# Down weights on a DMA queue of their own in a 32-expert decoder layer

### What is the reference?

```
logits = x2 @ w_router + b_router            # 32 experts
gates  = softmax(top 4 of logits)
for each expert e, on the tokens that chose it:
    hgu  = xblk @ w_gu[e] + b_gu[e]          # 1024 x 2048 weights, 8 MB
    gate = min(hgu[:, :1024], 7);  up = clip(hgu[:, 1024:], -7, 7)
    act  = gate * sigmoid(1.702 * gate) * (up + 1)
    y   += gates * (act @ w_down[e] + b_down[e])   # 1024 x 1024 weights, 4 MB
```

### Which lines change?

- SP starts gate-up weights only, in the experts' order, each chunk as soon as its places are free. The loops still stand, but no down stands in them. Down 0 (started before the first item) and the last expert's down stay on SP.
- ACT starts the down weights of experts 1 to 30, in `high`: it waits for the first half of the down before to be used, starts half 0 of the next expert's, waits for the second half, starts half 1, and then copies `y_high`.
- The first expert's gather is split: blocks 0 to 3 go to PSUM bank 5, blocks 4 to 7 to bank 4, each half has its own semaphore, DVE scales each half by itself, and gate-up 0 starts with the first half. The three filling products are gone, and two counting products move a little later (their PSUM bank is 6 instead of 4).

```diff
-RANK_BANKS = (6, 4, 0)
+RANK_BANKS = (6, 6, 0)
+FIRST_BANKS = (5, 4)
...
-            def item_down(i, e):
-                for h in range(2):
-                    sp.wait_ge(down_used, 4 * i + (2 * h - 2))
-                    load_down(e, h, True)
...
                 item_gu(i + 2, e2, 1)
-                item_down(i, i)
                 item_gu(i + 3, e3, 0)
-                item_down(i + 1, e1)
...
                 item_gu(i + 1, e1, 0)
-                item_down(i, i)
                 item_gu(i + 2, e2, 1)
-                item_down(i + 1, e1)
...
-            def high(i, gate=slot_gate, bank=4):
-                act.wait_ge(down_used, 4 * i + 4)
+            def high(i, gate=slot_gate, bank=4, e_next=None):
+                for h in range(2):
+                    act.wait_ge(down_used, 4 * i + (2 * h + 2))
+                    if e_next is not None:
+                        load_down(e_next, h)
...
             for k in range(KT):
-                last = mm(PS[:, 5, SLOTS * k:SLOTS * k + SLOTS], by_row(P, 1, k), pick_first[:], start=False,
-                          stop=(k == KT - 1))
-            last.then_inc(gathered, 1)
-            fill(FILL[1])
+                last = mm(first_rows(k), by_row(P, 1, k), pick_first[:], start=False, stop=(k % CH == CH - 1))
+                if k % CH == CH - 1:
+                    last.then_inc((first_gathered, gathered)[k // CH], 1)
...
-            keep_gathered(1)
+            for h, (wait, signal) in enumerate(((first_gathered, first_half_ready), (gathered, xg_ready))):
+                ks = slice(CH * h, CH * h + CH)
+                v.wait_ge(wait, 1)
+                tt(XgT[:, ks, :], PS[:, FIRST_BANKS[h], 0:CH * SLOTS].rearrange("p (k s) -> p k s", k=CH),
+                   g_ffn_cols[:, ks].unsqueeze(2).to_broadcast([P, CH, SLOTS]), ALU.mult).then_inc(signal, 1)
+            v.wait_ge(counted, 1)
```

More of the change, by code:

```diff
@@ L311, in build @@
         twice_ready = sem("twice_ready")
+        first_gathered = sem("first_gathered")
+        first_half_ready = sem("first_half_ready")
         gathered = sem("gathered")
@@ L410, in load_gu, with load_down @@
                              src).then_inc(gu_landed[CH * parity + m], 16)
-            def load_down(e, h, dynamic):
+            def load_down(e, h):
                 rows = slice(HALF * h, HALF * h + HALF)
-                src = w_down[0, bass.ds(e, 1), rows, :].rearrange("a (p j) n -> (a p) (j n)", j=CH) \
-                    if dynamic else w_down[0, e, rows, :].rearrange("(p j) n -> p (j n)", j=CH)
+                src = w_down[0, e, rows, :].rearrange("(p j) n -> p (j n)", j=CH)
                 sp.dma_start(down_ring[:, CH * h:CH * h + CH, :].rearrange("p j n -> p (j n)"), src
@@ L436, in _ @@
             sp.wait_ge(wo_split, 2)
-            load_down(0, 1, False)
+            load_down(0, 1)
             sp.wait_ge(wo_done, 3)
-            load_down(0, 0, False)
+            load_down(0, 0)
             for j in range(2):
@@ L511, in _ @@
                         before = sp.snap(r * E + 2 * pair + (E - 1))
-                        item_down(before, e_before)
                         item_gu(before + 1, e0, 0)
-                        item_down(before + 1, e0)
                         item_gu(before + 2, e1, 1)
@@ L775, in back, with load_down @@
                 nc.scalar.activation(gate[:], PS[:, bank, NT * P:NT * P + 1], ACT.Copy).then_inc(spread_ready, 1)
-            def high(i, gate=slot_gate, bank=4):
-                act.wait_ge(down_used, 4 * i + 4)
+            def load_down(e, h):
+                rows = slice(HALF * h, HALF * h + HALF)
+                act.dma_start(down_ring[:, CH * h:CH * h + CH, :].rearrange("p j n -> p (j n)"),
+                              w_down[0, bass.ds(e, 1), rows, :].rearrange("a (p j) n -> (a p) (j n)", j=CH)
+                              ).then_inc(down_landed[h], 16)
+            def high(i, gate=slot_gate, bank=4, e_next=None):
[3 more added lines that the diff above has]
+                        load_down(e_next, h)
                 act.wait_ge(spread_ready, 2 * i + 2)
@@ L794, in keep_gate, with item @@
                     back(before)
-            def item(i, before):
+            def item(i, before, e):
                 keep_gate(i, False, before)
-                high(before)
+                high(before, e_next=e)
             act.wait_ge(tails_turned, 1)
@@ L815, in _ @@
             act.wait_ge(stored, 16 * 6)
-            item(1, 0)
+            item(1, 0, 1)
             act.wait_ge(more_ready, 1)
@@ L819, in _ @@
             with act.Fori(0, more * E + (E - 3)) as m:
-                item(m + 2, m + 1)
+                item(m + 2, m + 1, (m + 2) % E)
             last, before = more * E + (E - 1), more * E + (E - 2)
@@ L1043, in _ @@
             count(0, below_small[:], 0, False, True).then_inc(ranks, 1)
-            count(1, ones[:], 2, True, False)
-            count(1, ones[:], 0, False, False)
             pe.wait_ge(pick_early, 1)
@@ L1051, in _, with first_rows, gather_parts @@
             route_rows(1, range(4, 8))
-            def gather_parts(k, parts, first, final):
+            def first_rows(k):
+                return PS[:, FIRST_BANKS[k // CH], SLOTS * (k % CH):SLOTS * (k % CH) + SLOTS]
+            def gather_parts(k, parts, first, final, rows=None):
                 m, q = divmod(k, 2)
                 for n, (part, t) in enumerate(parts):
-                    last = mm(PS[:, 5, SLOTS * k:SLOTS * k + SLOTS],
+                    last = mm(rows if rows is not None else PS[:, 5, SLOTS * k:SLOTS * k + SLOTS],
                               XP[:, part, 2 * P * m:2 * P * m + 2 * P].rearrange("t (p r) -> t r p", r=2)[:, q, :],
@@ L1063, in _ @@
             for k in range(KT):
-                gather_parts(k, ((0, 0), (2, 0), (4, 0), (6, 2)), k == 0, False)
+                gather_parts(k, ((0, 0), (2, 0), (4, 0), (6, 2)), k % CH == 0, False, first_rows(k))
             pe.wait_ge(mask_ready, 3)
+            count(1, ones[:], 2, True, False)
+            count(1, ones[:], 0, False, False)
             count(1, below_small[:], 1, False, True).then_inc(ranks, 1)
@@ L1110, in gate_up @@
             def gate_up(i, u, landed, two_before, bias=None):
-                pe.wait_ge(xg_ready, i + 1)
+                by_halves = type(i) is int and i == 0
+                pe.wait_ge(*((first_half_ready, 1) if by_halves else (xg_ready, i + 1)))
                 for k in range(KT):
+                    if by_halves and k == CH:
+                        pe.wait_ge(xg_ready, 1)
                     if k % 2 == 0:
```

### What did one profiled run look like?

The page is one execution under the profiler, slowest core; times in us unless marked ns, Lnnn a source line. Parts: engine busy times, 40 slices in busy tenths (PEclk is TensorE's granted clock), DMA queues, the critical chain, the costliest instruction groups (busy, mean ns, idle before and its releaser), DMA issues.

```text
span 1094.5 us, 17277 instructions
## 1 busy us (share of the span) xinstructions
PE 1054.6 (96%) x7087; PEld 512.6 (47%) x7088; DVE 457.6 (42%) x769; ACT 173.4 (16%) x293; POOL 10.0 (1%) x21
## 2 busy tenths in 40 slices
PE   8999999999999999999999999999999999999995
PEld 7999975444444333344443333333444333343332
DVE  5567666233333333333333333333333333323344
ACT  5445533100000000000000000000000000000012
POOL 1000100000000000000000000000000000000000
PEclk9999999999999999999999999999999999999998
DMA  9872899999999999999999999999999999999993
GB/s 299 274 221 77 311 416 356 430 428 426 429 429 428 427 430 429 428 428 429 429 427 430 429 427 428 429 429 427 428 429 427 428 429 429 427 428 428 428 424 158
DMA packets 52192, 432.68 MB, mean 395 GB/s; under 512 B 4597, under 2 KB 21513, under 8 KB 26171
## 3 DMA queue, kind: packets, MB, share of 16 engines
q1 hardware_dynamic: 50529, 430.52, 94.7%
q10 hardware_dynamic: 1634, 1.74, 0.6%
HBM read 431.10 MB, written 1.39 MB: 395 GB/s over the span
## 4 chain that ended last, share of the span: by engine, by line
PE 59%; DMA 36%; issue 3%; DVE 2%; SPq 1%; ACT 0%; ACTq 0%; DVEq 0%
DMA down_ring<-in_w_down_dram 21%; PE PS L1120 18%; PE PS L1146 15%; DMA gu_ring<-in_w_gu_dram 14%; PE PS L893 9%; PE PS L1056 3%; PE PS L924 2%; PE PS L1099 2%; PE PS L1101 1%; PE PS L1133 1%; PE PS L1131 1%; PE PS L1160 1%; DVE pick_twice L1557 1%; PE PS L960 1%; PE PS L951 1%
## 5 line engine op out<-in xcount | busy, mean ns | idle before, releaser
L1120 PE MATMUL PS<-gu_ring,XgT 128*64 128x512 f32 x2048 | 469.1, 599 | 5.0 <-DMA gu_ring<-in_w_gu_dram 4.7
L1120 PEld LDWEIGHTS PS<-gu_ring,XgT 128*64 128x64 f32 x2048 | 134.9, 136 | 268.9 <-issue 246.2
L1146 PE MATMUL PS<-down_ring,actT 128*64 128x512 f32 x992 | 221.8, 596 | 14.9 <-DMA down_ring<-in_w_down_dram 14.8
L1591 DVE TENSOR_TENSOR Y<-PS,Y 128x1024 f32<-128x1024 f32 (+1 forms) x96 | 117.0, 1220 | 252.9 <-PE PS L1101 252.9
L1146 PEld LDWEIGHTS PS<-down_ring,actT 128*64 128x64 f32 x992 | 67.6, 137 | 144.1 <-issue 117.5
L1622 DVE SCALAR_TENSOR_TENSOR y_low<-PS,slot_gate,y_high 128x512 fp32r<-128x512 f32 x31 | 23.3, 750 | 237.4 <-ACT y_high L780 237.4
L792 ACT ACTIVATE work<-PS 128x512 f32<-128x512 f32 x32 | 19.1, 598 | 454.6 <-PE PS L1120 454.6
L893 PE MATMUL PS<-h_high,win_high 128*128 128x264 f32 (+2 forms) x256 | 71.2, 287 | 0.0
L893 PE MATMUL PS<-h_high,win_low 128*128 128x264 f32 (+2 forms) x256 | 70.9, 286 | 0.0
L893 PE MATMUL PS<-h_low,win_high 128*128 128x264 f32 (+2 forms) x256 | 70.8, 286 | 0.0
L780 ACT ACTIVATE y_high<-PS,slot_gate 128x512 fp32r<-128x512 f32 x31 | 21.3, 688 | 264.0 <-PE PS L1146 264.0
(11 more groups left out here) (234 smaller groups left out, 779.1 us busy)
## 6 DMA issues: line engine op xcount, KB each, us to landing
gu_ring<-in_w_gu_dram SPq DMA_DIRECT2D x119, 2048.0 KB, 28.5
down_ring<-in_w_down_dram SPq DMA_DIRECT2D x62, 2048.0 KB, 22.3
gu_ring<-in_w_gu_dram SPq DMA_DIRECT2D x18, 1024.0 KB, 9.6
gu_ring<-in_w_in_dram SPq DMA_DIRECT2D x16, 1024.0 KB, 8.7
gu_ring<-in_w_down_dram SPq DMA_DIRECT2D x4, 1024.0 KB, 27.0
down_ring<-in_w_pool_up_dram SPq DMA_DIRECT2D x1, 2048.0 KB, 11.4
gu_ring<-in_w_conv_out_dram SPq DMA_DIRECT2D x2, 1024.0 KB, 6.1
down_ring<-in_w_o_dram SPq DMA_DIRECT2D x1, 2048.0 KB, 7.7
```

The costliest lines, as they stand in the source:

```text
L1120: last = mm(PS[SLOTS * h:SLOTS * h + SLOTS, b, :], XgT[:, k, :], w[:, D * b + HALF * h:D * b + HALF * h + HALF], start=(k == 0), stop=(k = ...
L1146: last = mm(PS[SLOTS * h:SLOTS * h + SLOTS, bank, :], acts[:, f % 4, f // 4, :], weights[:, f, HALF * h:HALF * h + HALF], start=(f == 0), ...
L1591: tt(Y[rows, t, :].rearrange("p (h n) -> p h n", h=2), PS[rows, bank:bank + 2, :], Y[rows, t, :].rearrange("p (h n) -> p h n", h=2), ALU.a ...
```

### What were the times without the change?

| what | time |
|---|---|
| three runs | 1095.62, 1096.61 and 1098.41 us, median 1096.61 |
| the profiled execution | 1096.35 us |
| its span, first to last instruction | 1094.5 us |
| PE busy | 1054.6 us |
| DVE busy | 457.6 us |
| ACT busy | 173.4 us |

### Faster or slower?

The edit cost 0.64% of the run time.

Six executions of the changed kernel have a median of 1102.24 us (1100.85 to 1107.87), six of the kernel before 1096.26 us. The ratio is 1.0064, with a 95% interval of 1.005 to 1.0078. So the change costs 6.0 us, where 1102.5 us and "slower" were forecast. The profiled execution took 1102.19 us, with a span of 1100.5 us, 6.0 us longer than the earlier trace rows.

What follows compares the result with a forecast made beforehand. The prediction took full DMA engines at 428 GB/s, and the order in which bytes land, to bound the kernel. It summed 1096.35 - 1.0 (gather) + 7.0 (order) = 1102.4, said 1102.5 us, 0.5% slower, range 1094 to 1110.

Steps and rivals of the forecast that it cites:

- The bound: From 200 to 1060 us, full DMA engines at 428 GB/s set the pace; landing order sets the kernel's end.
- The gather, -1.0: First gather split in halves: gate-up 0 starts near 175.8, shifting the whole transfer train by -1.0 us; bounds 0 to -1.3.
- SP and ACT, 0 each: SP loses 60 waits, adding no bytes per time; ACT's two starts delay `y_high` within 4 to 5 us of slack.
- The order, +7.0: Before gate-up 31's last chunk, down 30 takes half the bytes, pushing 7.0 us of gate-up 31's behind; bounds 5.6 to 9.8.
- the 2.85 us of fixed time: Transfer time around the bytes, from the quickest 1 MB load of 5.3 us; subtracted from 16.8 us before halving.
- the bound of 9.8 us: Upper bound of the landing-order loss at gate-up 31, if down 30 goes in whole.
- The waits: PE waits for gate-ups' last chunks, some 2 us per item after the lead, near 40 in all; near none for downs.
- The cover on PE: Once the lead is used up, PE waits some 2 us (29.4 - 27.4) per item for the gate-up's last chunk.
- Fuller engines: Rival: two queues keep the DMA engines fuller; at 1.3% more rate, 1091 us; chance 0.13.
- Neutral: Rival: only start time changes, PE does not feel moved landings; 1095.4 up to 1099 us; chance 0.11.
- Mixing costs rate: Rival: two mixed queues lower the DMA rate; 1% is 8.6 us, giving 1111 us; chance 0.08.
- Order of start: Rival: engines serve both queues by start order, down 29 landing behind gate-up 31; about +16, 1112 us; chance 0.06.

Runs made afterwards that it cites:

- experiment 2: The kernel before with the downs of experts 1 to 30 started by ACT, first gather as it was; 1103.69 us against 1096.0, ratio 1.007.
- experiment 7: The changed kernel with each down half loaded in two 1 MB transfers, runs per partition 8 KB instead of 16 KB; 1128.04 us against 1096.8.
- Experiment 3: The changed kernel with downs 21 to 30 back in SP's last loop, 1 to 20 staying on ACT; 1095.77 us against 1096.0, ratio 0.9997.
- experiment 6: The changed kernel with downs 27 to 30 back on SP in the last loop's order, 1 to 26 on ACT; 1100.23 us against 1096.8.
- Experiment 4: The kernel before with only down 30's two halves started by ACT, old gather; 1107.05 us against 1096.0, ratio 1.0092.
- Experiment 8: The changed kernel with six extra products before the last chunk of every gate-up from item 2 on; 1116.36 us against 1096.8.
- experiment 5: The kernel before, all downs on SP, but in the first loop's order (as places come free) to the end; 1112.43 us against 1096.8.
- experiment 9: The changed kernel with three extra products before the last chunk of gate-ups 12 to 27 only; 1102.6 us against 1096.39, ratio 1.006.

### Why was the prediction right?

**The bound.** Right. The rate stayed at 428 GB/s, and the time moved with the order of landing alone: the five kernels of experiments 2 to 6 move the same bytes at 426 to 428 GB/s in that stretch and lie between 1095.77 and 1112.43 us.

**The gather, -1.0.** Right within its bounds: 0.87 us by the rows, 1.3 us in the medians (0.3 to 2.2). Gate-up 0 starts at 174.54 and not near 175.8 because, in this execution, the gather's last products were 1.42 us early.

**SP and ACT, 0 each.** Right. SP waits 757 us and nobody is the worse for it. `y_high` is copied 5 us ahead of its scatter.

**The order, +7.0.** Right in mechanism and nearly in size: 7.7 us by the queue alone (experiment 2), 7.3 us between the changed kernel and the one with the gather alone (5.98 us over the kernel before, and 1.28 under it). Half and half in bytes was seen directly, and in experiment 7's stretch it goes with the packets' size, as the prediction argued from run lengths. The bytes can be counted too. The kernel with the gather alone and the changed one start the gather's last products at the same 172.52 us; these are the first one's use of gate-up 31's last chunk, and all that the DMA engines moved up to that use, 0 to 1055 us there and 0 to 1061.85 us in the changed kernel:

```profile
1055.00 1.94 PE L1128 MATMUL PS<-gu_ring,XgT 128*64 128x512 f32 x8 [0.31 <-DMA gu_ring<-in_w_gu_dram]
```

```profile
DMA packets 50974, 424.19 MB, mean 402 GB/s; under 512 B 4447, under 2 KB 21363, under 8 KB 25629
```

```profile
DMA packets 51226, 427.06 MB, mean 402 GB/s; under 512 B 4467, under 2 KB 21383, under 8 KB 25649
```

The chunk is used 6.85 us later, and 2.87 MB more have crossed ahead of it, 6.7 us at 428 GB/s. That is the term that the prediction put at 7.0, and so its size is no luck, though the 2.85 us of fixed time in it stand on one shortest load and no run tests them.

**Where the lateness arises.** The prediction counts the bytes at gate-up 31, and there the count comes out. PE feels them earlier: level at gate-up 23, 4.7 us late at 24, 5.7 at 28. (Beside the kernel with the gather alone, whose items start as early as its own, it is level within 2 us from gate-up 14 to 23, 6.8 us late at 24 and 6.4 at 31.) In the kernel before, gate-ups 21 to 25 start at PE's own pace (756.79 to 866.37 us, 27.40 for each), while the changed kernel goes on waiting for bytes. Experiment 3, which puts SP's last loop back (it begins with gate-up 22 and down 21), has that pace too (gate-ups 22 to 25, 783.19 to 865.37). So the loss arises where that loop begins, and experiment 6, which goes back to it from down 27 on only, comes too late for most of it. In the items with bias products PE wins back under 1 us each (experiment 6), as the prediction said beside its sum: lateness collected by then stays, for the most part. Experiment 4 is another sum: there down 30 goes in whole, the bound of 9.8 us that the prediction gives.

**The waits.** Half right: all on gate-ups, none on downs, 33.8 us where near 40 were forecast. But not 2 us in each item: waits of about 3.0 and 0.9 us take turns at first (532.96, 590.47, 621.08, 678.60, 709.18 in PE's time line), with items between that show none.

**The cover on PE.** The claim that PE waits about 2 us in every item suggests room for extra work there. Experiment 8 shows that there is none in the early items.

**The rivals.** Fuller engines: 428 GB/s, not 431 or more. Neutral: refuted by experiment 2. Mixing costs rate: none lost. Order of start: the changed kernel doesn't have it; experiment 5, which does, has the rival's price.

What stays open: why the waits take turns, why executions of the changed kernel lie further apart (1100.85 to 1107.87 us) than those of the kernel before (1095.14 to 1098.41), and how experiment 7's 31 us divide. The waits for downs and a rate of 424 instead of 428 GB/s both bear on it, and were not separated.

### What carries over to other kernels?

Where the DMA engines are full, ask which bytes can land last, not which engine starts them: a second queue takes a share by packets at once, and so puts what stands in it ahead of what stands in the first. In a stretch that is not the last it cost about 1 us here (experiment 3); for the end keep an order written by hand in one queue: here the kernel before with the split gather alone (1094.72 us) is better than both. Work added to an engine that seems to have idle time is free only in the stretch in which it idles.

### What was not expected of the hardware?

Two queues shared by packets and not by bytes: 50.0% and 49.7% of the engines' time with equal packets, 70.9% and 31.3% with ACT's at half the size, each in one stretch in which both had work.

After a wait of 3 us in which PE was busy for 0.57 of 3.5 us, the granted clock of the next 3.2 us was 0.60, and eight products took 3.18 instead of 1.94 us; after waits of about 1 us they took 1.94 us (experiment 9). In a stretch paced by transfers this cost nothing (1102.6 against 1102.24 us).
